# MLP weight units fetched in pairs: one 2 MB transfer into two neighbouring ring buffers instead of two of 1 MB

### What does this kernel compute?

```python
D_MODEL, SEQ, MLP_HIDDEN = 2048, 512, 8192

def squared_relu_mlp(h, w_up, w_down):
    return jnp.square(jax.nn.relu(h @ w_up)) @ w_down

def sublayer(x, c_act, w_ada, b_ada, g_pre, g_post, fn):
    shift, scale, gate = jnp.split(c_act @ w_ada + b_ada, 3, axis=-1)
    h = rmsnorm(x, g_pre) * (1 + scale[:, None, :]) + shift[:, None, :]
    return x + gate[:, None, :] * rmsnorm(fn(h), g_post)

x = sublayer(x, c_act, w_ada[0], b_ada[0], norm_pre[0], norm_post[0], mla_mixer)
x = sublayer(x, c_act, w_ada[1], b_ada[1], norm_pre[1], norm_post[1], squared_relu_mlp)
```

### What does the change do?

From unit 119 on, up to the four quartered units, units are taken two by two (119 and 120, 121 and 122, ..., 257 and 258: 70 pairs; every pair is of one kind and of neighbouring indices). SyncE goes through the first unit's wait, then the second's, and then issues one transfer for both, whose source is two units 1 MB apart in memory and whose destination is 16 KB per partition in two neighbouring buffers. One semaphore, that of the first, tells of both. So that a pair never goes round the ring's end, the buffer of unit `u` becomes `(u + 1) % 14` for all units. The layout of the weights in memory and all work on the engines stay as they were.

```diff
+PAIRED = AT["up", 0]
+
+def slot_of(u):
+    return (u + 1) % RAW
+
+def pair_first(u):
+    return u - (u - PAIRED) % 2 if u >= PAIRED and ORDER[u] not in QUARTERED else u
...
     def filled(eng, x):
         u = AT[x]
-        eng.wait_ge(raw_full[u % RAW], 16 * (u // RAW + 1))
-        return raw[:, u % RAW, :]
+        first = pair_first(u)
+        eng.wait_ge(raw_full[first % RAW], 16 * (first // RAW + 1))
+        return raw[:, slot_of(u), :]
...
             if u >= RAW:
                 read(sp, ORDER[u - RAW])
             src = units[x[0]][x[1]]
-            if x not in QUARTERED:
-                sp.dma_start(raw[:, u % RAW, 0:src.shape[1]], src).then_inc(raw_full[u % RAW], 16)
-            else:
+            if x in QUARTERED:
                 for n in range(4):
-                    sp.dma_start(raw[:, u % RAW, blocks[n]], src[:, blocks[n]]).then_inc(piece_full[x, n], 16)
+                    sp.dma_start(raw[:, slot_of(u), blocks[n]], src[:, blocks[n]]).then_inc(piece_full[x, n], 16)
+            elif u < PAIRED:
+                sp.dma_start(raw[:, slot_of(u), 0:src.shape[1]], src).then_inc(raw_full[u % RAW], 16)
+            elif u != pair_first(u):
+                both = units[x[0]][x[1] - 1:x[1] + 1].rearrange("i p n -> p i n")
+                sp.dma_start(raw[:, slot_of(u) - 1:slot_of(u) + 1, :], both).then_inc(raw_full[(u - 1) % RAW], 16)
```

More of the change, by code:

```diff
@@ L530, in piece_hi_of @@
             used(act, SPLITS[PART[x] - SPLIT])
-            A(parts_of(x)[0][:, blocks[n]], raw[:, AT[x] % RAW, blocks[n]], ACT.Copy).then_inc(piece_hi, 1)
+            A(parts_of(x)[0][:, blocks[n]], raw[:, slot_of(AT[x]), blocks[n]], ACT.Copy).then_inc(piece_hi, 1)
         hidden_out(0)
@@ L793, in piece_lo_of @@
             high, low = (v[:, blocks[n]] for v in parts_of(x))
-            V.tensor_tensor(low, raw[:, AT[x] % RAW, blocks[n]], high.bitcast(F32), ALU.subtract).then_inc(piece_lo, 1)
+            V.tensor_tensor(low, raw[:, slot_of(AT[x]), blocks[n]], high.bitcast(F32), ALU.subtract).then_inc(piece_lo, 1)
         for step in STEPS[1:]:
```

### What did one profiled run look like?

One profiled execution on the slowest core, in us unless ns is written; L12 is line 12 of the kernel. 1 busy time (PEld: TensorE's weight loads), 2 busy tenths in 40 slices (PEclk: granted clock), 3 DMA queues, 4 the chain that ended last, 5 costly groups with the idle time before them and its releaser, 6 DMA issues.

```text
span 857.2 us, 6682 instructions; the slowest of 8 cores (845.3 to 857.2 us)
## 1 busy us (share of the span) xinstructions
PE 670.3 (78%) x2444; PEld 404.3 (47%) x2444; DVE 582.5 (68%) x501; ACT 314.3 (37%) x334; POOL 35.3 (4%) x31
## 2 busy tenths in 40 slices
PE   3319689999999999997777667658658888778775
PEld 1113333449956775432455445435346545445452
DVE  0789788637657675617778777677676776667577
ACT  3310101121211120104265445345446555566565
POOL 1291000000000000000000000000000000000001
PEclk9759797788878899998698898799889999999998
DMA  8999999889999999999999999999999999999994
GB/s 263 348 347 341 329 340 333 268 295 317 349 344 346 328 348 343 341 325 346 343 348 320 344 349 346 322 348 341 344 328 341 346 344 326 339 342 347 331 313 126
DMA packets 41041, 281.54 MB, mean 328 GB/s; under 512 B 4593, under 2 KB 4721, under 8 KB 7410
## 3 DMA queue, kind: packets, MB, share of 16 engines
q1 hardware_dynamic: 40640, 280.08, 96.8%
q10 hardware_dynamic: 370, 1.05, 0.5%
HBM read 280.59 MB, written 0.52 MB: 328 GB/s over the span
## 4 chain that ended last, share of the span: by engine, by line
DMA 52%; PE 23%; DVE 14%; SPq 5%; ACT 4%; issue 2%; DVEq 0%; ACTq 0%
DMA raw<-w_dn 25%; DMA raw<-w_up 15%; DMA raw<-w_ada 9%; DVE acc L592 8%; PE ps L863 4%; PE ps L922 4%; DMA raw<-w_uk 4%; PE ps L945 4%; DVE split L761 3%; ACT split L475 2%; SPq L302 2%; SPq L299 2%; PE ps L840 2%; PE ps L885 2%; PE ps L958 1%
## 5 line engine op out<-in xcount | busy, mean ns | idle before, releaser
L761 DVE TENSOR_TENSOR split<-raw,split 128x2048 fp32r<-128x2048 f32 x107 | 244.5, 2291 | 117.4 <-ACT split L475 117.4
L475 ACT ACTIVATE split<-raw 128x2048 fp32r<-128x2048 f32 x107 | 204.1, 1911 | 175.7 <-DMA raw<-w_up 119.4
L592 DVE SCALAR_TENSOR_TENSOR acc<-raw,csil,acc 128x1024 f32<-128x1024 f32 x180 | 238.7, 1326 | 36.7 <-DMA raw<-w_ada 27.7
L1031 PE MATMUL ps<-split,h_parts 128*128 128x512 f32 x192 | 91.2, 475 | 72.6 <-DVE split L761 69.6
L1031 PE MATMUL ps<-split,small 128*128 128x512 f32 x252 | 103.9, 412 | 35.4 <-DVE split L761 35.0
L1032 PE MATMUL ps<-split,small 128*128 128x512 f32 x252 | 98.7, 392 | 0.0
L1031 PEld LDWEIGHTS ps<-split,h_parts 128*128 128x128 f32 x192 | 43.0, 224 | 104.5 <-issue 64.8
L1032 PE MATMUL ps<-split,h_parts 128*128 128x512 f32 x192 | 85.6, 446 | 0.0
L1031 PEld LDWEIGHTS ps<-split,small 128*128 128x128 f32 x252 | 47.2, 187 | 64.6 <-issue 54.2
L863 PE MATMUL ps<-raw,feat 128*128 128x512 f32 x128 | 67.9, 679 | 0.0
L1049 PE MATMUL ps<-raw,feat 128*64 128x512 f32 x128 | 58.4, 598 | 0.0
(11 more groups left out here) (145 smaller groups left out, 592.7 us busy)
## 6 DMA issues: line engine op xcount, KB each, us to landing
raw<-w_ada SPq DMA_DIRECT2D x96, 1024.0 KB, 28.6
raw<-w_up SPq DMA_DIRECT2D x64, 1024.0 KB, 33.4
raw<-w_dn SPq DMA_DIRECT2D x60, 1024.0 KB, 33.5
raw<-w_wo SPq DMA_DIRECT2D x16, 1024.0 KB, 21.3
raw<-w_uq SPq DMA_DIRECT2D x6, 1024.0 KB, 17.7
feat<-xt SPq DMA_DIRECT2D x4, 1024.0 KB, 15.9
raw<-w_cq SPq DMA_DIRECT2D x4, 1024.0 KB, 27.5
raw<-w_ckv SPq DMA_DIRECT2D x4, 1024.0 KB, 28.8
```

Source lines behind the costliest of these rows:

```text
L475: A(parts_of(x)[0], src, ACT.Copy).then_inc(hi_done, 1)
L592: op_ = V.scalar_tensor_tensor(out=to, in0=src[:, k], scalar=csil[:, 0, row:row + 1], in1=to, op0=ALU.mult, op1=ALU.add)
L761: V.tensor_tensor(low, src, high.bitcast(F32), ALU.subtract).then_inc(lo_done, 1)
L1031: M(o, st, low[:, cols], start=first, stop=False)
```

### How long did it take before?

| What | Value |
|---|---|
| Time, median of 3 executions | 858.44 us (857.08 to 860.71) |
| Profiled execution: span of its slowest core | 857.2 us |
| Profiled execution: spans of the 8 cores | 845.3 to 857.2 us |
| Moved by DMA on that core | 281.54 MB, mean 328 GB/s |
| TensorE matmul busy | 78% of the span |
| VectorE busy | 68% |
| ScalarE busy | 37% |
| SyncE's queue q1: time of its packets, share of 16 engines' span | 96.8% |
| Transfer of an MLP unit, issue to landing | 33.4 us (up), 33.5 us (down), median |

### What happened to the run time?

The edit hardly moved the run time (+0.41%).

| | Before | After |
|---|---|---|
| Median | 859.65 us (9 runs, 855.28 to 861.27) | 862.68 us (9 runs, 861.04 to 865.54) |
| Ratio to before | 1 | 1.0041, 95% interval 1.0024 to 1.0058 |
| Profiled execution, span of the slowest core | 857.2 us | 861.5 us |
| Profiled execution, mean of the 8 cores' spans | 853.4 us | 854.2 us |

The change costs 0.41% by the ratio, 3.5 us of 859.65; the medians themselves lie 3.0 us apart. First the page of the kernel after, the lines that answer to the earlier trace rows: packets are fewer by 1,120, all of them under 512 B; the bytes are the same.

The account below looks back on a forecast made before the run. The prediction took the stream of weights through the DMA engines to set the time: 858.4 us, less 1.5 for fewer closings, plus 0.5 for waiting at the end, gives 857.4 us, range 848 to 867.

Parts of the forecast that it names:

- VectorE and ScalarE catch up against the quarters; I add 0.5 us.: At the end, ScalarE (0.63 us) and VectorE (0.69 us) catch up against a quarter's 0.80 us; 0.5 us added.
- The last pair's second unit isn't split.: At the end, the last pair's second unit isn't split; named with the engines' catching up in the 0.5 us added.
- 70 closings less, at most 3 us; I take 1.5 us off.: In the weight stream, 70 fewer transfers save their completion-signalling packets: at most 3 us, taken as 1.5 us.
- The bound of 0.044 us for one: From the quarters at the end: 1 MB costs 0.13 us more with three more closings, so one at most 0.044 us.
- The queue keeps enough work, the engines shouldn't run dry.: In SyncE's queue, 33 us from issue to landing keeps more than 20 us of work, despite later buffer refills.
- The rival, a stream slowed to 322 GB/s by the alternating source: Pairs' 147 MB at 322 instead of 343 GB/s: 28 us added, half gives 872 us; slower by over 0.5%: chance 0.21.
- The frame, that a change counts only by the stream's rate or the tail: In the MLP, a change counts only if it alters the bytes per microsecond or the tail.

### Why was the prediction wrong?

The forecast was 1.0 us faster (857.4 from 858.4 us), the measurement 3.5 us slower (ratio 1.0041); it lies in the stated range (848 to 867 us) and within the 0.5% given the highest chance, but on the other side. The main cause of the loss is the last pair. Its first unit, 257, is read only when unit 258 has landed too: TensorE began it 4.5 us after that landing instead of 2.1 us in the mean, and as it then has work without a gap up to the end, it can't catch up. With this one pair, and 69 times two single transfers, the kernel took 1.0046 times the time before (interval 1.0010 to 1.0082); with the pairs up to unit 250 and eight single units behind them 0.9974 (0.9945 to 1.0003); with single transfers that are only read in pairs 1.0031 (1.0000 to 1.0062).

- **"VectorE and ScalarE catch up against the quarters; I add 0.5 us."** This step failed. It looked at the two engines that split (ScalarE and VectorE, held against a quarter's 0.80 us) and left out the third, TensorE, which multiplies. After the last pair TensorE has unit 257 (2.0 us on the slowest core), unit 258 (3.6 us) and sixteen quarters of two matmuls that start 0.23 us apart (7.5 us): 13.1 us without a gap, from 838.5 to 851.6 us, though the quarters had all landed by 844.4. On the slowest core before, it began unit 257 at 832.4 and was level with the landings again by 842. On four other cores before it already ran through for the same 13.1 us from the start of unit 257, so that no slack was left there to take up a late unit 257; the rows of the prediction are those of the slowest core, one of those that had some. The measured size of the term is 2 to 3 us: the time from unit 258's landing to the core's end went from 25.9 to 27.9 us in the mean, that from the last quarter's from 12.8 to 15.8.
- **"The last pair's second unit isn't split."** The prediction counted this as a help. It saves ScalarE 1.9 us and VectorE 2.3 us, but costs TensorE 3.65 us where a split unit costs it about 2.0. With three quarters of that multiplication left out of the changed kernel, a core ended 25.3 us after the pair in the mean instead of 27.9.
- **"70 closings less, at most 3 us; I take 1.5 us off."** They were removed (under 512 B there are 3,473 packets instead of 4,593), but a closing (the small packet with which an engine signals that its part has landed) takes 9 ns of a DMA engine in the trace, so the 70 of each engine came to 0.6 us. The bound of 0.044 us for one had put all the extra time of the quarters on their closings. The stream's rate on the slowest core was 339 GB/s before and after, so the 1.5 us did not show.
- **"The queue keeps enough work, the engines shouldn't run dry."** Right: the DMA share was 1.00 from 370 to 800 us, with 36 to 37 us from a pair's issue to its landing.
- **The rival, a stream slowed to 322 GB/s by the alternating source.** It did not happen. The stretch from 540 to 560 us that gave this rate, with single transfers, ran at 343 GB/s with pairs, and the whole MLP stream with pairs at 339 to 340 on every core. With all pairs but the last four the time was 0.9974 of that before, by its interval at most 1.0003.
- **The frame, that a change counts only by the stream's rate or the tail**, held. The tail was named, and given 0.5 us where it was 2 to 3.

The Trainium skill, in "DMA: Bandwidth & Descriptors", section "Measured (HBM→SBUF, 128 partitions, SWDGE, issued from GpSimd)", gives 341 GB/s for 1 MB and 425 for 16 MB with one core streaming, and adds that with both cores of a pair streaming each gets roughly 358 GB/s. The trace lies 5% under the second figure and shows no growth with size: with all cores streaming and transfers queued behind each other, 1 MB and 2 MB both ran at 339 GB/s on the slowest core.

What stays open: whether the 66 pairs away from the end gain anything (0.9974, interval up to 1.0003); how the loss divides between the plain lateness of unit 257 and the lower clock that two cores of the changed kernel had in the tail; and whether the rest of the 3.5 us, beyond the 2.0 us of the tail from unit 258's landing, is more than scatter between executions.

### What carries over to other kernels?

Where a stream of weights sets the pace, the size of a transfer that already fills the queue was nearly free to choose in the middle here (1 MB or 2 MB), but not at the end: what counts there is how early each piece may be read, and how much every engine has still to do once the last whole unit has landed. Add that work up for each engine, TensorE too, and hold it against the time in which the rest of the stream lands, on every core and not only on the slowest: here four of eight had no slack in TensorE even before. If transfers are joined, the last few are left single, as in the run where that took the loss away.

### What did the runs show of the hardware?

- On some cores the wait for the last pair was followed by a lower clock of TensorE. With the last pair alone joined, an idle time of 2.91 us was followed by a stretch at a mean granted clock of 0.62, with matmuls 0.43 us apart instead of 0.23 (1.2 GHz against 2.4), and the end came 29.1 us after the landing; on the three cores that kept the full clock it was 27.5 to 28.0 us. The change itself had 29.1 us and the lower clock on two of its eight cores, after waits of 2.99 and 2.81 us, and 27.5 or 27.6 on the others, after 1.1 to 2.2 us. The wait alone doesn't decide it: with the last pair alone joined, one core waited 3.20 us and kept the full clock.
- The 16 DMA engines do not finish a transfer together. Between the first and the last of the 16 counts of a 1 MB transfer of the MLP lay 2.4 to 7.9 us in the mean, by core, in the kernel before, where a transfer takes 3.1 us of the stream. The Trainium skill, in "DMA: Bandwidth & Descriptors", section "Why a DMA increments its semaphore by 16 and not by 1", says that the engines finish independently and the semaphore counts them; the trace agrees. With 2 MB transfers the spread was of the same size, 2.5 to 6.3 us.
- A packet that signals completion took 9 ns of a DMA engine by its record, against a median of 309 ns for one of 8 KB (slowest core, before).
